# Another order of the experts' units in a two-layer decoder trunk with routed experts

## The chip, the cores and the metric

The kernel runs as one program on one core of a Trainium2 chip. The metric is the device time of one execution in microseconds, the median of several runs. All arithmetic is in float32.

## What is computed

Each of two layers mixes tokens with four attention variants, projects the result, adds it to its input, and then sends every token through two of 32 experts. The expert part of the reference, cut down:

```python
SEQ, D_MODEL, D_EXPERT = 1024, 1024, 256
N_GROUPS, EXPERTS_PER_GROUP, TOP_K, DEPTH = 4, 8, 2, 2

def hierarchical_moe(xn, w_rg, b_rg, w_re, b_re, w1, w3, w2):
    ...                                  # top-1 group, then top-2 experts inside it
    def expert_block(args):
        xb, e = args
        hid = jax.nn.silu(xb @ w1[e]) * (xb @ w3[e])
        return hid @ w2[e]
    ...

def hybrid_layer(x, ...):
    ...                                  # four kinds of attention
    h = x + mix @ w_o
    return h + hierarchical_moe(rmsnorm(h, norm2_g), ...)
```

One expert's weights are w1 and w3 (1024 x 256 each) and w2 (256 x 1024): three matrices of 1.05 MB. There are 1024 tokens and two experts for each, so 2048 rows of tokens in all, spread unevenly over 32 experts.

## The kernel before

**Units.** Once a layer's routing is known, the experts are ranked by how many tokens they have. The expert stage works through 21 *units* of 128 token rows. There are three kinds of unit, made by `plan_units`: two *fixed* ones (ranks 0 and 1, one expert each), sixteen that come in pairs (each has an expert of its own on 96 of its rows and shares a third expert with its partner on the other 32; in the diff such a pair is a "T"), and three *shared* ones (two small experts, 64 rows each; in the diff a "P"). Units are counted from 0, in the order in which they run.

**What one unit does.** On TensorE: the first product (line 1801: tokens times w1 and w3, 16 to 64 matmuls), the turning of the next unit's tokens (line 1785), the second product of the unit before (line 1816: hidden values times w2), the turning of the hidden values (line 1837). GpSimd gathers each unit's token rows from HBM ahead of it and scatters its results behind it (its queue is q0). ScalarE and VectorE empty the banks in between.

**Weights.** SBUF has room for five experts (`SETS`), kept in five sets. Ranks 0 to 3 and the first rank that comes up after them are loaded ahead. The other 27 experts are loaded into a set when the last unit that uses the set's expert is done with it. Call them load 1 to load 27, in the order in which units first need them. SyncE issues them on one queue (q1), by this loop, where `hm` is counted up at the end of a unit's first product and `ym` at the end of its second:

```python
for n in range(U):
    taken = [(c, expert(r)) for c, r in units[n].loads]
    if taken:
        sp.wait_ge(g.hm.sem, g.hm.at(done, n + 1))
    for c, e in taken:
        load_w13(c, e)
    if left:
        sp.wait_ge(g.ym.sem, g.ym.at(done, n))
    for c, e in left:
        load_w2(c, e)
    left = taken
```

So the *pair* w1, w3 of a load (2.10 MB, line 1546) goes out behind the first product of the unit that frees its set, and its w2 (1.05 MB, line 1550) behind the second product of that unit, one unit later. TensorE waits in `hidden(n)` for the pairs of a unit's experts and in `expert_rows(n)` for their w2. After unit 18's second product, layer 0 also loads the next layer's input weights into two of the sets (line 286), and SyncE waits for them before the layer ends (line 2194).

**Which unit needs which load.** Worked out from `plan_units`: with the order before, loads 1 to 27 are ranks 4, 19, 5, 6, 20, 7, 8, 21, 9, 26, 27, 10, 22, 11, 12, 23, 13, 14, 24, 15, 28, 29, 30, 31, 16, 25, 17. The shared units are units 10, 17 and 18. Unit 17 needs loads 21 and 22, unit 18 loads 23 and 24, unit 19 loads 25 and 26, unit 20 loads 26 and 27. The units 0 to 17 free 1, 1, 1, 2, 1, 2, 1, 2, 1, 2, 2, 1, 2, 1, 2, 1, 2, 2 sets; the last three free none that is filled again.

Of the kernel before, what the change touches and what calls it, by code (L numbers as in the profile page):

```python
# [30 lines left out]
P = 128  # L31
EPS = 1e-6
NEG = -1e30
HD = 64
# [1270 lines left out]
ALONE, FULL, AT_ONCE = 2, 18, 4  # L1305
# [1 line left out]
FIRST_KEY = 2.0 ** 18  # L1307
SETS = 5

SHARED_AFTER = (3, 6, 6)  # L1310


class Unit:
# [5 lines left out]

def plan_units(experts_n):  # L1320

    triples = (FULL - ALONE) // 2
    units = [Unit(f, [f], [[(0, P)]]) for f in range(ALONE)]
    quarters = [(q, q + QUARTER) for q in range(0, P, QUARTER)]
    shared = FULL + triples
    for i in range(triples):
        for n in range(2):
            f = ALONE + 2 * i + n
            units.append(Unit(f, [f, FULL + i], [quarters[:3], quarters[3:]]))
        for i_, after in enumerate(SHARED_AFTER):  # L1330
            if after == i:
                units.append(Unit(FULL + i_, [shared + 2 * i_, shared + 2 * i_ + 1], [[(0, HD)], [(HD, P)]]))
    assert shared + 2 * len(SHARED_AFTER) == experts_n
    needed = []
    for u in units:
        needed += [r for r in u.ranks if r not in needed]
    needed = list(range(AT_ONCE)) + [r for r in needed if r >= AT_ONCE]
    left_by = {r: max(n for n, u in enumerate(units) if r in u.ranks) for r in needed}
    place = {r: (c, 0) for c, r in enumerate(needed[:SETS])}
    first_loads, todo = [(c, r) for c, r in enumerate(needed[:SETS])], needed[SETS:]  # L1340
    for n, u in enumerate(units):

        u.sets, u.loads = [place[r] for r in u.ranks], []
        for r in u.ranks:
            if left_by[r] == n and todo:
                c, use = place[r]
                place[todo[0]] = (c, use + 1)
                u.loads.append((c, todo.pop(0)))
    assert not todo

    assert all(c >= 2 for u in units[-2:] for c, _ in u.sets)
    return units, first_loads


def route_signals(s):
# [35 lines left out]

    g.xz = sig("token_rows_zeroed", 0)
    units, first_loads = plan_units(E)
    U = len(units)
    even = [(U + 1) // 2, U // 2]
# [46 lines left out]
def route_experts(nc, s, g, layer):  # L1442
    NT, KT, D, R, NG, E, F = s.NT, s.KT, s.D, s.R, s.NG, s.E, s.F
    bk, pairs, ins = s.banks, s.bank_pairs, s.ins
    w = s.r_proj
    units, first_loads = plan_units(E)
    U = len(units)
    last_layer = layer == s.L - 1
# [809 lines left out]
```

## Time and profile before

| | us |
|---|---|
| median of 3 runs (lowest to highest) | 2030.53 (2027.88 to 2030.59) |
| the profiled execution, its own time | 2031.68 |
| span of its trace, first to last instruction | 2029.9 |
| TensorE busy in it | 1849.4 (91%) |
| expert stage of layer 0, first product of unit 0 to second product of unit 20 | 714.23 to 992.76 |
| expert stage of layer 1 | 1709.76 to 1988.58 |

The profiled execution is 1.15 us above the median of the runs and 1.8 us longer than its own span. Times inside it are counted from the first instruction. TensorE's busy share says little here: matmuls overlap, and a wait of a few microseconds is found only in the rows of the stretch where it stands.

### The profile page before, as it was taken

What the parts mean: (1) busy time and instruction counts of PE and PEld (TensorE: products, weight loads), DVE (VectorE), ACT (ScalarE), POOL (GpSimd) and SP (SyncE); (2) the same over time, 40 slices, a digit from 0 to 9 for tenths busy, and PEclk for the clock granted to TensorE, in tenths of its full rate; (3) what the DMA queues carried; (4) which work ended last, traced back from release to release, by engine and by line L of the source; (5) the groups of instructions that cost most, each with busy time, mean ns of one, the idle gap of its engine ahead of it and who ended that gap; (6) DMA issues with size and microseconds to landing.
All of it is one profiled execution on the core that took longest, in us unless ns stands there. A gap on an engine that the chain in (4) does not pass through costs nothing. (4 is left out here: it accounts for less than half of the span.)

```text
span 2029.9 us, 29200 instructions
## 1 busy us (share of the span) xinstructions
PE 1849.4 (91%) x11200; PEld 1015.6 (50%) x11200; DVE 712.6 (35%) x2085; ACT 555.0 (27%) x1313; POOL 327.2 (16%) x372
## 2 busy tenths in 40 slices
PE   7999998999899799998699999899998997999982
PEld 4555555676655443333255555567675554333321
DVE  0111115677534422222212221266773443222214
ACT  2121216655522201010121121366563221111100
POOL 0333321011100011111013332310200001111100
PEclk9999998999999799998899999999999997999986
DMA  7000010001081369999822110100204315899976
GB/s 259 11 21 11 0 39 14 1 25 71 25 313 63 136 256 417 423 416 405 299 84 83 42 52 0 52 2 1 95 2 173 121 53 197 347 421 422 418 325 263
DMA packets 92344, 322.58 MB, mean 159 GB/s; under 512 B 19760, under 2 KB 33712, under 8 KB 75824
## 3 DMA queue, kind: packets, MB, share of 16 engines
q1 hardware_dynamic: 70704, 271.92, 34.4%
q0 software_dynamic: 12096, 33.57, 4.2%
q10 hardware_dynamic: 9408, 15.23, 2.2%
q8 instruction: 91, 1.49, 0.3%
q14 instruction: 45, 0.37, 0.0%
HBM read 292.37 MB, written 38.80 MB: 163 GB/s over the span
## 5 line engine op out<-in xcount | busy, mean ns | idle before, releaser
L426 PE MATMUL banks<-r_win,r_tile 128*128 128x384 f32 (+3 forms) x1536 | 531.3, 505 | 8.3 <-DVE r_tile L564 4.5
L426 PEld LDWEIGHTS banks<-r_win,r_tile 128*128 128x128 f32 x1536 | 292.6, 192 | 225.7 <-issue 61.9
L1801 PE MATMUL banks<-r_win,r_proj 128*32 128x512 f32 (+2 forms) x1040 | 235.5, 609 | 22.8 <-DMA r_win<-in_w 18.5
L1649 PE MATMUL banks<-r_proj,r_tile 128*128 128x512 f32 x512 | 236.6, 604 | 0.2 <-DVE r_proj L2063 0.2
L1801 PE MATMUL banks<-r_proj 128*32 128x512 f32 (+1 forms) x1088 | 199.5, 601 | 7.0 <-DMA r_proj<-in_w 5.3
L1096 ACT ACTIVATE r_win<-r_win 128x256 f32<-128x256 f32 (+7 forms) x256 | 177.3, 695 | 29.0 <-DVE r_win L1168 20.7
L979 PE MATMUL banks<-r_win 64*128 64x512 f32 (+3 forms) x704 | 137.0, 509 | 19.6 <-DVE r_win L1140 10.3
L1649 PEld LDWEIGHTS banks<-r_proj,r_tile 128*128 128x128 f32 x512 | 92.4, 191 | 93.3 <-issue 92.8
L990 PE MATMUL banks<-fixed,r_win 128*128 128x128 f32 x984 | 132.4, 280 | 6.9 <-ACT r_win L1104 6.9
L990 PEld LDWEIGHTS banks<-fixed,r_win 128*128 128x128 f32 x984 | 106.2, 141 | 49.8 <-issue 43.3
L496 ACT ACTIVATE r_proj<-banks,rx 128x384 f32<-128x384 f32 (+1 forms) x80 | 48.1, 601 | 296.5 <-PE banks L426 296.5
L1007 PE MATMUL banks<-r_win,r_proj 128*64 128x128 f32 x1968 | 127.0, 278 | 1.5 <-DVE r_tile L1233 1.4
L2158 DVE SCALAR_TENSOR_TENSOR r_proj<-banks,rs,r_proj 128x256 f32<-128x256 f32 x42 | 20.3, 484 | 304.2 <-ACT r_proj L1895 304.2
L1801 PEld LDWEIGHTS banks<-r_win,r_proj 128*32 128x32 f32 (+2 forms) x1040 | 67.6, 122 | 116.6 <-issue 111.1
L597 DVE TENSOR_SCALAR r_proj<-banks,rl 128x256 f32<-128x256 f32 x16 | 7.7, 483 | 323.5 <-PE banks L447 323.5
L1104 ACT ACTIVATE r_win<-banks 128x512 f32<-128x512 f32 (+1 forms) x148 | 84.5, 571 | 132.2 <-PE banks L990 132.2
L1816 PE MATMUL banks<-r_win,r_proj 128*32 128x512 f32 (+2 forms) x520 | 116.1, 595 | 0.8 <-ACT r_proj L1900 0.8
L646 POOL TENSOR_TENSOR r_tile<-r_proj 128x512 f32<-128x512 f32 (+1 forms) x64 | 63.2, 987 | 321.8 <-ACT r_proj L496 294.3
L1007 PEld LDWEIGHTS banks<-r_win,r_proj 128*64 128x64 f32 x1968 | 106.2, 137 | 16.1 <-issue 12.2
L1816 PE MATMUL banks<-r_proj 128*32 128x512 f32 (+1 forms) x544 | 104.4, 617 | 5.2 <-DMA r_proj<-in_w 5.2
L1895 ACT ACTIVATE r_proj<-banks,rs 128x256 f32<-128x256 f32 x42 | 19.9, 475 | 316.5 <-PE banks L1801 316.5
L1801 PEld LDWEIGHTS banks<-r_proj 128*32 128x32 f32 (+1 forms) x1088 | 53.1, 111 | 93.9 <-issue 93.9
(229 smaller groups left out, 2091.5 us busy)
## 6 DMA issues: line engine op xcount, KB each, us to landing
r_win<-in_w SPq DMA_DIRECT2D x96, 1024.0 KB
r_proj<-in_w SPq DMA_DIRECT2D x78, 1024.0 KB
r_tile<-in_w SPq DMA_DIRECT2D x18, 1024.0 KB
r_win<-in_w_in SPq DMA_DIRECT2D x6, 1536.0 KB, 20.4
r_proj<-in_w_o SPq DMA_DIRECT2D x2, 4096.0 KB, 13.7
residual<-r_tile ACTq DMA_DIRECT2D x16, 512.0 KB, 2.9
out<-r_tile SPq DMA_DIRECT2D x16, 512.0 KB, 7.6
r_win<-expert_rows SPq DMA_DIRECT2D x16, 512.0 KB, 10.9
```

The source lines that it names most:

```text
L426: mm = pe.matmul(bk[b][:, 0:CHUNKS[c]], uT[j][:, k, :], w_ch[c][:, k, :], start=(k == 0), stop=(k == KT - 1))
L496: nc.scalar.activation(dst, bk[b][:, 0:(384 if c == 4 else CHUNKS[c])], ACT.Copy, scale=s.rx[:, j, 2:3]).then_inc(g.mo.sem, 1)
L646: nc.gpsimd.tensor_tensor(sqb[:, 512 * m:512 * m + w], pq, pq, ALU.mult).then_inc(g.sq.sem, 1)
L979: mm = pe.matmul(bk[2 * it.j + it.bank + c // 512][:, 0:cw], qT[x][rows, qb * P:(qb + 1) * P], kT[x][rows, at + c:at + c + cw], start=True ...
L990: mm = pe.transpose(bank[:, b * P:(b + 1) * P], weights[st.slot][:, (at + b) * P:(at + b + 1) * P], s.ident[:, :])
L1007: mm = pe.matmul(O[HD * it.j:HD * (it.j + 1), qb % HALF * P:(qb % HALF + 1) * P], pm[st.m][:, it.kb0 + b, v0:v0 + HD], pT[st.i % 2][:, (it ...
L1096: nc.scalar.activation(p, p, ACT.Exp, bias=top, scale=-1.0, accum_out=den[:, x, it.j, it.qb:it.qb + 1]).then_inc(g.ex.sem, 1)
L1104: nc.scalar.activation(pT[st.i % 2][:, at * P:(at + count) * P], ring_bank("w", (st.i, n))[:, 0:count * P], ACT.Copy).then_inc(g.ra.sem, 1)
L1649: mm = pe.matmul(bk[2 * (t % 2) + c][:, :], mix[t][:, k, :], s.w_o[:, k, 512 * c:512 * c + 512], start=(k == 0), stop=(k == KT - 1))
L1801: mm = pe.matmul(bk[2 + j][at, 0:2 * F].rearrange("p (c n) -> p c n", c=2), xT[j][:, k, at], w13[c][:, :, k, :], start=(k == 0), stop=(k = ...
L1816: mm = pe.matmul(bk[6 + b][at, :], hidT[j][:, k, at], w2[c][:, k, 512 * b:512 * b + 512], start=(k == 0), stop=(k == F // P - 1))
L2158: v.scalar_tensor_tensor(out=hid[j], in0=bk[2 + j][:, F:2 * F], scalar=slot_gates[:, col:col + 1], in1=sil[j], op0=ALU.mult, op1=ALU.mult) ...
```

## The change

The order of the units is written out as a string, and with it the shared units stand elsewhere. Nothing else is changed: the same 21 units, the same five sets, the same rules by which a set is freed and filled.

```diff
 SETS = 5
 
-SHARED_AFTER = (3, 6, 6)
+ORDER = "PTTPTTTTTPT"
...
 def plan_units(experts_n):
 
-    triples = (FULL - ALONE) // 2
     units = [Unit(f, [f], [[(0, P)]]) for f in range(ALONE)]
     quarters = [(q, q + QUARTER) for q in range(0, P, QUARTER)]
-    shared = FULL + triples
-    for i in range(triples):
-        for n in range(2):
-            f = ALONE + 2 * i + n
-            units.append(Unit(f, [f, FULL + i], [quarters[:3], quarters[3:]]))
-        for i_, after in enumerate(SHARED_AFTER):
-            if after == i:
-                units.append(Unit(FULL + i_, [shared + 2 * i_, shared + 2 * i_ + 1], [[(0, HD)], [(HD, P)]]))
-    assert shared + 2 * len(SHARED_AFTER) == experts_n
+    triples, shared = itertools.count(), itertools.count()
+    first_shared = FULL + (FULL - ALONE) // 2
+    for kind in ORDER:
+        if kind == "T":
+            i = next(triples)
+            for f in (ALONE + 2 * i, ALONE + 2 * i + 1):
+                units.append(Unit(f, [f, FULL + i], [quarters[:3], quarters[3:]]))
+        else:
+            i = next(shared)
+            units.append(Unit(FULL + i, [first_shared + 2 * i, first_shared + 2 * i + 1], [[(0, HD)], [(HD, P)]]))
+    assert sorted({r for u in units for r in u.ranks}) == list(range(experts_n))
```

The shared units are now units 2, 7 and 18. Loads 1 to 27 are ranks 27, 18, 4, 19, 5, 28, 29, 6, 20, 7, 8, 21, 9, 10, 22, 11, 12, 23, 13, 14, 24, 15, 30, 31, 16, 25, 17 (rank 26 is loaded ahead in place of rank 18). From load 23 on they are the ranks that they were, and units 18, 19 and 20 need loads 23 to 27 as before. The units 0 to 17 free 1, 1, 2, 1, 2, 1, 2, 2, 1, 2, 1, 2, 1, 2, 1, 2, 1, 2 sets.

Two places on SyncE show it; `r_win`, `r_proj` and `r_tile` are the buffers in which the sets lie, `in_w1`, `in_w3`, `in_w2` the matrices in HBM. All lines behind the edit move down by one.

First place, behind the first products of units 2 and 3 in layer 0, before: the pair of load 3, w2 of load 2, then the pairs of loads 4 and 5 and w2 of load 3.

```order
L1546 DMA r_proj<-in_w1 128x2048
L1546 DMA r_proj<-in_w3 128x2048
L1550 DMA r_win<-in_w2 128x2x1024
...
L1546 DMA r_proj<-in_w1 128x2048
L1546 DMA r_proj<-in_w3 128x2048
L1546 ISA
L1546 DMA r_tile<-in_w1 128x2048
L1546 DMA r_tile<-in_w3 128x2048
L1550 DMA r_proj<-in_w2 128x2x1024
```

The same place now: the pairs of loads 3 and 4 and w2 of load 2, then the pair of load 5 and w2 of loads 3 and 4.

```order
L1547 DMA r_tile<-in_w1 128x2048
L1547 DMA r_tile<-in_w3 128x2048
L1547 ISA
L1547 DMA r_win<-in_w1 128x2048
L1547 DMA r_win<-in_w3 128x2048
L1551 DMA r_win<-in_w2 128x2x1024
...
L1547 DMA r_proj<-in_w1 128x2048
L1547 DMA r_proj<-in_w3 128x2048
L1551 DMA r_tile<-in_w2 128x2x1024
```

What moved: the pair of load 4 stands one unit earlier, and its w2 with it.

Second place, behind the first products of units 16 and 17 in layer 0, before: the pairs of loads 24 and 25, w2 of load 23, then the pairs of loads 26 and 27 and w2 of load 24.

```order
L1546 DMA r_win<-in_w1 128x2048
L1546 DMA r_win<-in_w3 128x2048
L1546 ISA
L1546 DMA r_proj<-in_w1 128x2048
L1546 DMA r_proj<-in_w3 128x2048
L1550 DMA r_win<-in_w2 128x2x1024
...
L1546 DMA r_proj<-in_w1 128x2048
L1546 DMA r_proj<-in_w3 128x2048
L1546 ISA
L1546 DMA r_tile<-in_w1 128x2048
L1546 DMA r_tile<-in_w3 128x2048
L1550 DMA r_win<-in_w2 128x2x1024
```

The same place now: the pair of load 25 and w2 of loads 23 and 24, then the pairs of loads 26 and 27 and w2 of load 25.

```order
L1547 DMA r_proj<-in_w1 128x2048
L1547 DMA r_proj<-in_w3 128x2048
L1551 DMA r_win<-in_w2 128x2x1024 x2
...
L1547 DMA r_tile<-in_w1 128x2048
L1547 DMA r_tile<-in_w3 128x2048
L1547 ISA
L1547 DMA r_proj<-in_w1 128x2048
L1547 DMA r_proj<-in_w3 128x2048
L1551 DMA r_proj<-in_w2 128x2x1024
```

What moved: the pair of load 24 now goes out one unit earlier, behind unit 15, and w2 of load 24 stands ahead of the pair of load 26, where it stood behind that of load 27.

## Rows read from the trace of the kernel before

**Rows 1.** The page: the span, and GB/s moved in 40 equal slices.

```profile
span 2029.9 us, 29200 instructions
...
GB/s 259 11 21 11 0 39 14 1 25 71 25 313 63 136 256 417 423 416 405 299 84 83 42 52 0 52 2 1 95 2 173 121 53 197 347 421 422 418 325 263
```

**Rows 2.** Layer 0 by stretch: busy by engine, granted PE clock, DMA share, GB/s.

```profile
745.00:757.00 12.00, 12.00 (x87) 4.80 (x84) 3.31 (x8) 1.50 (x4) 2.03 (x2) 1.00 0.92 338
757.00:762.00 5.00, 5.00 (x44) 2.12 (x43) 1.85 (x4) 0.51 (x2) 1.02 (x1) 1.00 0.85 301
762.00:800.00 38.00, 38.00 (x338) 13.33 (x340) 11.28 (x29) 5.18 (x11) 6.09 (x6) 1.00 1.01 415
...
920.00:955.00 35.00, 26.42 (x178) 9.56 (x172) 6.68 (x16) 2.88 (x6) 4.57 (x5) 0.86 1.02 421
```

**Rows 3.** Layer 1 by stretch, the same columns.

```profile
1740.00:1752.00 12.00, 12.00 (x87) 4.84 (x86) 3.46 (x9) 1.50 (x4) 2.04 (x2) 1.00 0.88 327
1752.00:1757.00 5.00, 5.00 (x48) 1.78 (x50) 2.30 (x5) 0.69 (x2) 1.02 (x1) 1.00 0.88 314
```

**Rows 4.** TensorE's timeline, layer 0: start, duration, [idle before]; units 4, 5, 11, 18, 19, 20.

```profile
762.05 7.07 PE L1801 MATMUL banks<-r_win,r_proj 128*32 128x512 f32 x64
...
774.30 0.63 PE L1801 MATMUL banks<-r_proj 128*32 128x512 f32 x3
...
850.32 1.50 PE L1801 MATMUL banks<-r_proj 128*32 128x512 f32 x12 [2.41 <-DMA r_proj<-in_w]
...
951.14 9.08 PE L1801 MATMUL banks<-r_win,r_proj 128*64 128x512 f32 x32 [8.58 <-DMA r_win<-in_w]
...
965.40 1.92 PE L1801 MATMUL banks<-r_proj 128*32 128x512 f32 x16
...
977.45 0.63 PE L1801 MATMUL banks<-r_tile,r_proj 128*32 128x512 f32 x3
```

**Rows 5.** TensorE's waits in layer 1's expert stage: us in total, times, longest.

```profile
PE banks L1801 <- DMA r_win<-in_w: 11.6, 2, 9.9
...
PE banks L1801 <- DMA r_proj<-in_w: 2.9, 1, 2.9
```

**Rows 6.** The chain that ended last, layer 1: start, us; units 18, 19, 20.

```profile
1920.25 25.64 DMA r_win<-in_w
...
1946.12 9.93 PE banks L1801 x32
...
1961.31 7.00 PE banks L1801 x64
...
1973.34 7.00 PE banks L1801 x64
```

**Rows 7.** Stretches behind a wait, columns as in rows 2.

```profile
951.10:955.50 4.40, 4.36 (x12) 1.55 (x14) 0.00 (x0) 0.00 (x0) 0.00 (x0) 0.54 1.01 422
955.50:960.30 4.80, 4.80 (x23) 1.56 (x20) 0.00 (x0) 0.04 (x1) 0.00 (x0) 1.00 0.86 360
...
1845.20:1849.00 3.80, 3.79 (x24) 1.39 (x28) 0.00 (x0) 0.00 (x0) 0.00 (x0) 0.61 1.02 425
```

**Rows 8.** SyncE's issues in layer 0: start, duration; loads 1 and 2, 3, 4, 26.

```profile
724.23 10.32 SPq L1546 DMA_DIRECT2D r_win<-in_w  x4
...
745.31 0.97 SPq L1546 DMA_DIRECT2D r_proj<-in_w  x2
...
757.07 0.93 SPq L1546 DMA_DIRECT2D r_proj<-in_w  x2
...
937.50 2.56 SPq L1546 DMA_DIRECT2D r_proj<-in_w  x2
```

**Rows 9.** DMA traffic of 724 to 734, then of 880 to 937 us: packets, MB.

```profile
q1 hardware_dynamic: 288, 2.10, 55.1%
...
DMA packets 4860, 23.80 MB, mean 418 GB/s; under 512 B 746, under 2 KB 746, under 8 KB 3172
...
q1 hardware_dynamic: 3648, 20.54, 86.9%
```

## Prediction

> **What bounds the kernel now.** I read the page first: in its GB/s row [rows 1] two plateaus stand out, near 420 GB/s, slices 15 to 18 and 35 to 37. They are the expert stages of the two layers, and the change touches nothing else. Then I read the stages by stretch. From 762 us on, layer 0 moves 415 to 421 GB/s with the DMA engines fully busy, whether TensorE works all the time (762 to 800) or not (920 to 955) [rows 2]. Before that, at 745 to 762, it moves 338 and then 301; layer 1 has the same dip, 327 and 314 [rows 3]. Then TensorE's timeline: a unit takes 12.25 us where nothing is late (774.30 - 762.05), so unit 20 would begin 15 units behind unit 5, at 774.30 + 183.75 = 958.05. It begins at 977.45, so 19.4 us are lost in layer 0 [rows 4]. The waits for weights that show are 2.41 us at unit 11 and 8.58 at unit 18; in layer 1 the largest is 9.9 [rows 4, 5].
>
> Five sets do not change the arithmetic of supply. At 880 to 937 us, weights are 20.54 of 23.80 MB moved [rows 9], so 0.86 of 420 GB/s, 361 GB/s, goes to them, and an expert of 3.15 MB takes 8.7 us. A paired unit uses up 1.5 experts, 13.1 us of supply for 12.25 us of TensorE; a shared one two, 17.4 us. Both kinds are short of weights. The queue, not the order of needs, sets when the last loads land: the chain shows a transfer for unit 18 issued at 1920.25 that lands 25.64 us later [rows 6], most of it in line. So I count megabytes ahead of the loads that decide, and ask whether the line ever runs empty.
>
> **The change, part by part.** No instruction is added or removed on TensorE: the same 21 units, and a shared unit of 32 matmuls fills the same 7 us as a paired one of 64. What moves is the order of 81 transfers on one queue.
>
> *Start of the stage.* Load 1 is now needed by unit 2. Its pair goes out at 724.23 [rows 8], and 2.10 MB of weights, a whole pair, have moved by 734 [rows 9]. Unit 4 begins at 762.05, so unit 2 some 24 us earlier, at 738: covered by about 4 us, price nothing. With the cover gone, the wait would count in full at unit 2 but vanish in the queue's later lead over TensorE.
>
> *Unit 2 frees two sets instead of one.* The pair of load 4 goes out at about 745.3 instead of 757.07 [rows 8], into the dip. Filled to 420 GB/s, the dip would take (420 - 338) x 12 + (420 - 301) x 5 = 0.98 + 0.60 = 1.58 MB more in layer 0, and 1.12 + 0.53 = 1.65 MB in layer 1 [rows 2, 3]. That is 3.8 and 3.9 us of a full line. Below, the bound is nothing, if what limits the dip is not the want of issues. I take the middle between filling the first stretch alone and both, 1.3 and 1.4 MB, 3.1 and 3.3 us, since the stretch right behind shows that the rate can be held with gathers and scatters beside it. All later loads then stand that much further ahead.
>
> *End of the stage.* Load 24's pair, for unit 18, goes out behind unit 15 instead of 16. In line ahead of it stand 23 pairs either way, but w2 of loads 1 to 21 instead of 1 to 22: 1.05 MB less, 2.5 us at 420. Unit 18 can begin at 951.14 - 3.1 - 2.5 = 945.5, and in layer 1 at 1946.1 - 3.3 - 2.5 = 1940.3 [rows 4, 6]. That is the gain.
>
> *Where the stall goes.* Next is unit 19, which needs load 26. Ahead of its pair stand 25 pairs either way, but w2 of 1 to 24 instead of 1 to 23: 1.05 MB more. In the trace of before, that pair landed no sooner than the line allows: behind load 24's (951.1) came pair 25, w2 of 23 and pair 26, 5.24 MB, 12.5 us: 963.6. And no later than 965.40, when unit 19 began without a wait [rows 4]. Middle 964.5. In layer 1: 1945.9 + 12.5 = 1958.4, at the latest 1961.3 [rows 6], middle 1959.9. Now: 964.5 - 3.1 + 2.5 = 963.9, and 1959.9 - 3.3 + 2.5 = 1959.1. Unit 18 hands over 14.26 us behind its start in layer 0 (965.40 - 951.14) and 15.2 in layer 1 [rows 4, 6], so TensorE would be ready for unit 19 at 959.8 and 1955.5. It waits 4.1 and 3.6 us there. The wait is moved by one unit, not removed.
>
> *The clock behind that wait.* Unit 18's first product took 9.08 us instead of 7.07 [rows 4]: TensorE had stood idle for 8.58 us, and then ran 4.4 us at a granted 0.54, near the lower of its two levels (1.2 GHz), before it was back at 1.00 [rows 7]. A wait of 2.9 us in layer 1 also had 0.61 behind it [rows 5, 7]. Bounds for unit 19: nothing and 2.9 us (9.93 against 7.00 in layer 1 [rows 6]). I take 2.0, since waits of 3.6 and 4.1 us lie between 2.9 and 8.58, both of which lowered the clock.
>
> *Sum.* Unit 20 begins one unit, 12.05 us, and the clock's 2.0 behind unit 19: 963.9 + 14.05 = 977.95 against 977.45, +0.5. In layer 1: 1959.1 + 12.03 + 2.0 = 1973.1 against 1973.3, -0.2. Together +0.3. Stalls at units 9 to 17 cost nothing as long as the queue stays over 20 us deep, as it is [rows 6]: SyncE's next issue comes late, but the line does not run empty. Layer 0's exit waits for the next layer's input weights, issued behind unit 18's second product. The last two w2 go out earlier than before, since unit 17's second product is no longer held up; what that clears from the line is at most 1.05 MB, 2.5 us, and I take nothing, as the engines were not full at that point. Against the profiled execution the sum is 2031.68 + 0.3 = 2032.0; its own time is 1.15 above the median, so 2030.8 for a median.
>
> **A page that speaks against the middle term.** The Trainium skill, page "DMA: Bandwidth & Descriptors", section "Bandwidth", says that for transfers between HBM and SBUF the HBM side binds, at about 358 GB/s, though it also reports 425 for one core alone. The rows of this trace hold 415 to 421 for 190 us [rows 2]. By the page's lower figure the dip at 338 would be nearly full already, the early gain about 1.5 us instead of 3.1, the extra w2 2.9 us instead of 2.5, and the sum near +4. The rows decide for 420.
>
> **Rivals.** *A, the waits go.* If a load's landing hangs on when it is issued and not on what is ahead, load 24, issued 12 us sooner, lands before unit 18 is ready, no earlier stall is left, and unit 17's first product ends at 774.30 + 12 x 12.25 + 7.07 = 928.4. Pair 26 went out at 937.50 and landed by 965.4, 27.9 us [rows 4, 8]; from 928.6 that is 956.5, so unit 20 at 956.5 + 14.05 = 970.6, -6.9 in layer 0 and as much in layer 1: 2017. For it: the issue of load 24 lies on the chain [rows 6]. Against it: a full line in every stretch from 762 [rows 2].
>
> *B, the clock stays up at unit 19.* The sum loses 2 x 2.0 and becomes -3.7, up to 2.5 more if layer 0's exit gains: 2024.5 to 2027. For it: the waits are half of that at unit 18. Against it: the 0.61 behind 2.9 us [rows 7].
>
> *C, slower: the dip cannot be filled.* If 301 to 338 GB/s is all that the engines take there, with the gathers for the first units and small packets beside the weights, nothing comes sooner and the additional w2 ahead of load 26 is paid in full: +0.3 + 3.1 + 3.3 = +6.7, 2037.2. It decides from where the gain in the dip is under the w2's 1.05 MB. For it: the DMA share there is 0.85 to 0.92, not far from full [rows 2]. Against it: the same queue holds 415 right behind. The skill's figure above would act in this direction.
>
> **How the numbers follow.** A measurement of this kernel tells 0.2%, 4 us, from no change. The forecast, line full and one wait traded for another, has 0.52, all but a little of it within 4 us. A has 0.12. B has 0.18; two thirds of it fall beyond 4 us. C has 0.15, nearly all slower. The rest, 0.03, is an effect at the layers' ends that I do not see. Faster: 0.12 + 0.12 + 0.01 = 0.25; slower: 0.15; same: 0.60. The time is that of the forecast, 2030.8. The range takes in B and C, 2021 to 2037.5, and leaves out most of A; the forecast's own range, from the ends of the landing times and the clock, is 2026 to 2035.
>
> **What would show it.** Unit 18 should wait less and begin near 945.5 in layer 0, unit 19 should now show a wait for a weight transfer of 3 to 5 us, and begin near 964; unit 20 within 2 us of 977.5. The stretch 745 to 757 should rise to about 400 GB/s. The clock should fall behind unit 19's wait. I am wrong if unit 19 begins without a wait (A), if the dip stays at 338 (C), or if the rate on the plateau is no longer 420.

## The result and the profile after

The change makes the kernel slower by a third of a per cent. The 95% interval of the ratio does not contain 1, so the loss is clear of noise, and the time lies just above the top of the predicted range, 2037.5.

| | before | changed |
|---|---|---|
| median of the runs (lowest to highest) | 2030.53 (2027.88 to 2032.57, 5 runs) | 2037.89 (2034.12 to 2040.02, 5 runs) |
| ratio to before, 95% interval | | 1.0035 [1.0022, 1.0047], that is +4.5 to +9.5 us |
| profiled execution, span | 2029.9 | 2036.1 |

The page of the changed kernel, its span and its GB/s in 40 slices [rows 1]. The plateaus are about as high as before. Slices 14 and 34 (counted from 0, as in the prediction), where the stages begin, read 301 and 372 instead of 256 and 347. In part that is a shift of the slices: unit 2 begins 6.2 and 1.4 us nearer to their start than before. So the dip is read from stretches further down.

```profile
span 2036.1 us, 29196 instructions
...
GB/s 258 11 21 11 0 52 2 1 61 35 28 309 63 158 301 419 420 418 390 249 84 70 42 52 14 39 2 1 94 2 204 89 52 204 372 422 420 416 289 262
```

In this execution layer 0's stage begins 2.8 us sooner and layer 1's 2.9 us later than before, through parts that the change does not touch. So all starts below are counted from the start of unit 2, the first unit that the change alters. First the two rows of TensorE's timeline (start, duration) that fix it in the kernel before, then those of the changed kernel: units 2, 18, 19 and 20 in layer 0, the same in layer 1 [rows 4].

```profile
738.04 0.63 PE L1801 MATMUL banks<-r_proj 128*32 128x512 f32 x3
...
1732.45 0.63 PE L1801 MATMUL banks<-r_proj 128*32 128x512 f32 x3
```

```profile
733.99 0.64 PE L1802 MATMUL banks<-r_tile,r_proj 128*64 128x512 f32 x1
...
941.28 0.65 PE L1802 MATMUL banks<-r_win,r_proj 128*64 128x512 f32 x2 [3.17 <-DMA r_win<-in_w]
...
961.57 1.08 PE L1802 MATMUL banks<-r_proj 128*32 128x512 f32 x3 [7.95 <-DMA r_tile<-in_w]
...
976.24 0.63 PE L1802 MATMUL banks<-r_proj 128*32 128x512 f32 x3
...
1736.31 0.65 PE L1802 MATMUL banks<-r_win,r_proj 128*64 128x512 f32 x2
...
1943.52 0.65 PE L1802 MATMUL banks<-r_win,r_proj 128*64 128x512 f32 x2 [1.19 <-DMA r_win<-in_w]
...
1964.93 1.07 PE L1802 MATMUL banks<-r_proj 128*32 128x512 f32 x3 [9.07 <-DMA r_win<-in_w]
...
1979.67 0.63 PE L1802 MATMUL banks<-r_proj 128*32 128x512 f32 x3
```

The long wait has moved from unit 18 (8.58 and 9.9 us [rows 4, 5]) to unit 19 (7.95 and 9.07); of the old one 3.17 and 1.19 us are left at unit 18. Starts behind unit 2, layer 0 / layer 1:

| | unit 18 | unit 19 | unit 20 |
|---|---|---|---|
| before | 213.1 / 213.7 | 227.4 / 228.8 | 239.4 / 240.8 |
| changed | 207.3 / 207.2 | 227.6 / 228.6 | 242.3 / 243.4 |
| difference | -5.8 / -6.5 | +0.2 / -0.2 | +2.8 / +2.5 |

Unit 18 gains 6 us, unit 19 gains nothing, and unit 20 loses 2.5 to 2.8. The two losses add up to 5.4 us (2.84 + 2.54), inside the interval of +4.5 to +9.5. The span of this execution grew by 6.2; the other 0.8 lies outside the stretches from unit 2 to unit 20. Single executions can't settle it: from the end of layer 0's last second product to the start of layer 1's stage they take 717 to 724 us (717.0 before, 721.1 changed, but 717.4 with the changed order in run 4 and 719.7 with the old one in run 8).

The chain of waits that ended last, layer 1 (start, us): the issue of load 26's pair, its transfer, the first products of units 19 and 20 [rows 6]. Here the transfer on the chain is that of unit 19; before it was that of unit 18. Unit 19's first product takes 9.78 us, where it took 7.00.

```profile
1937.14 0.05 SPq L1547
...
1940.37 24.22 DMA r_win<-in_w
1964.59 0.34 issue
1964.93 9.78 PE banks L1802 x64
...
1979.73 5.27 PE banks L1802 x45
```

Stretches of the changed kernel behind its waits, columns as in rows 2 (the figure ahead of the last two is the granted clock) [rows 7]: unit 18 in layer 0 behind 3.17 us, unit 19 behind 7.95, unit 19 in layer 1 behind 9.07.

```profile
941.00:945.00 4.00, 3.72 (x18) 1.61 (x20) 0.00 (x0) 0.00 (x0) 0.00 (x0) 1.00 1.00 401
...
960.00:966.50 6.50, 4.93 (x24) 1.36 (x28) 0.00 (x0) 0.00 (x0) 0.00 (x0) 0.50 0.73 299
...
1963.00:1970.00 7.00, 5.07 (x24) 1.35 (x28) 0.00 (x0) 0.00 (x0) 0.00 (x0) 0.50 0.64 263
```

Behind the long waits TensorE ran at 0.50, its lower level (1.2 GHz), and behind the 3.17 us at 1.00.

Now the line. First the changed kernel by stretch, layer 0, at 0, 7, 19 and 24 us behind unit 2's start, and the 75 us from 140 us behind it on [rows 2]; then before, the first and the last two of the same stretches.

```profile
733.99:740.99 7.00, 7.00 (x33) 2.21 (x32) 2.79 (x5) 0.85 (x2) 1.33 (x1) 1.00 0.97 349
740.99:752.99 12.00, 12.00 (x86) 4.83 (x85) 3.34 (x8) 1.53 (x4) 2.02 (x2) 1.00 0.95 364
752.99:757.99 5.00, 5.00 (x28) 2.22 (x27) 1.89 (x4) 0.51 (x2) 1.02 (x1) 1.00 1.02 422
757.99:795.99 38.00, 38.00 (x331) 13.39 (x332) 11.27 (x29) 5.13 (x11) 6.09 (x6) 1.00 1.02 418
...
873.99:913.99 40.00, 38.46 (x343) 13.31 (x335) 11.60 (x29) 5.26 (x11) 6.59 (x7) 1.00 1.01 416
913.99:948.99 35.00, 31.83 (x254) 12.13 (x247) 6.76 (x17) 3.34 (x7) 4.54 (x5) 1.00 1.01 411
```

```profile
738.04:745.04 7.00, 7.00 (x65) 1.98 (x64) 2.80 (x5) 0.85 (x2) 1.32 (x1) 1.00 0.97 367
...
878.04:918.04 40.00, 40.00 (x350) 13.71 (x346) 10.22 (x25) 4.52 (x10) 6.08 (x6) 0.97 1.02 419
918.04:953.04 35.00, 26.42 (x191) 9.54 (x192) 8.05 (x21) 3.62 (x8) 5.06 (x5) 0.88 1.02 421
```

The second part of the dip is filled, 301 to 422. Of the first only a third is, 338 to 364, with the DMA engines 0.95 busy, and 18 GB/s are lost ahead of it. The gain is (349 - 367) x 7 + (364 - 338) x 12 + (422 - 301) x 5 = 0.79 MB (1.0 MB in layer 1 by the same sum). In those 75 us the changed kernel moves 3 and 10 GB/s less, and 0.47 MB of the lead is gone (0.41 MB in layer 1).

### The profile page after: what moved, and what is told of

Its sections match the earlier page's. It is cut to its first block and busy times, and to the rows that moved or that the text cites. A ratio compares the mean times of both kernels' runs of the same rounds, so it can differ in the third digit from the quotient of the medians.

```text
span 2036.1 us, 29196 instructions
## 1 busy us (share of the span) xinstructions
PE 1851.1 (91%) x11200; PEld 1016.8 (50%) x11200; DVE 712.7 (35%) x2085; ACT 554.6 (27%) x1313; POOL 327.0 (16%) x372
## 5 line engine op out<-in xcount | busy, mean ns | idle before, releaser
L1802 PE MATMUL banks<-r_win,r_proj 128*32 128x512 f32 (+2 forms) x1024 | 247.2, 601 | 8.8 <-DMA r_win<-in_w 4.4
L1802 PE MATMUL banks<-r_proj 128*32 128x512 f32 (+1 forms) x992 | 190.4, 618 | 21.7 <-DMA r_win<-in_w 9.1
L1817 PE MATMUL banks<-r_win,r_proj 128*32 128x512 f32 (+2 forms) x512 | 124.9, 606 | 3.9 <-issue 3.9
L1817 PE MATMUL banks<-r_proj 128*32 128x512 f32 (+1 forms) x496 | 98.6, 604 | 1.6 <-ACT r_proj L1901 1.6
## 6 DMA issues: line engine op xcount, KB each, us to landing
r_proj<-in_w_o SPq DMA_DIRECT2D x2, 4096.0 KB, 13.3
```

What stands on the lines that cost most here:

```text
L1802: mm = pe.matmul(bk[2 + j][at, 0:2 * F].rearrange("p (c n) -> p c n", c=2), xT[j][:, k, at], w13[c][:, :, k, :], start=(k == 0), stop=(k = ...
L1817: mm = pe.matmul(bk[6 + b][at, :], hidT[j][:, k, at], w2[c][:, k, 512 * b:512 * b + 512], start=(k == 0), stop=(k == F // P - 1))
```

## The experiments

Each is one edit of the changed kernel, or of the kernel before where that is said. Starts of units are given in us behind unit 2, layer 0 / layer 1. Two theories compete: *line* (the queue is full, a transfer lands when the megabytes ahead of it are moved; theory L of the expectations) and *issue* (it lands some 25 us behind its issue; theory I).

**1. Two w2 fewer ahead of load 26's pair.** SyncE issues w2 of loads 23 and 24 behind the pair of load 26 and ahead of that of load 27.

```diff
+if n == U - 5:
+    for c, e in taken:
+        load_w13(c, e)
+    held, left = left, taken
+    continue
+if n == U - 4:
+    load_w13(*taken[0])
+    sp.wait_ge(g.ym.sem, g.ym.at(done, n - 1))
+    for c, e in held:
+        load_w2(c, e)
+    load_w13(*taken[1])
+else:
+    for c, e in taken:
+        load_w13(c, e)
...
```

> The changed order, with one edit on SyncE: w2 of loads 23 and 24 go out behind the pair of load 26 and ahead of the pair of load 27, where they stood ahead of both. Theory L (a full line: what lands when is set by the megabytes ahead): pair 26 has 2.1 MB less ahead, so it lands 5.0 to 5.8 us sooner and unit 19 begins at about 956 instead of 961.6 in layer 0 and 1959.5 instead of 1964.9 in layer 1; w2 of 23 and 24 still come in time for unit 18's second product, some 8 us behind unit 19's start; pair 27 has the same ahead as it had. With the shorter wait the clock stays up or falls less. Unit 20 is 5 to 8 us sooner in each layer, the median 2022 to 2028, below that of before. Theory I (a transfer takes some 26 us from its issue whatever is ahead of it): no change, 2038.

Measured: 2022.64 (2018.26 to 2024.23), ratio to before 0.9956 [0.9942, 0.9970]. Unit 19 began 221.8 / 222.4 us behind unit 2, 5.8 and 6.2 sooner, unit 20 at 233.8 / 234.5. The chain in layer 1, where unit 2 begins at 1729.16:

```profile
1930.30 0.05 SPq L1547
...
1930.87 20.39 DMA r_win<-in_w
1951.26 0.34 issue
1951.60 7.07 PE banks L1814 x64
```

The pair goes out 201.1 us behind unit 2, as in the changed kernel (1937.14 - 1736.31 = 200.8), and lands at 222.1 instead of 228.3. So *line*: 6.2 us for two w2. The slow matmuls are gone too (7.07), in this execution; run 8 has another. Not all of the gain in layer 0 reaches the end. SyncE's first issue behind the wait for the next layer's input weights (line 345) stands 13.3 us behind the end of unit 20's second product, 10.0 in the changed kernel: 3.3 us go there.

**2. One w2 more ahead of it.** The w2 of load 25 goes ahead of the pairs of loads 26 and 27.

```diff
+if n == U - 4:
+    sp.wait_ge(g.ym.sem, g.ym.at(done, n))
+    for c, e in left:
+        load_w2(c, e)
+    left = []
 for c, e in taken:
```

> The change, with w2 of load 25 also issued ahead of the pair of load 26 (one w2 more ahead; nothing else moves). If the line decides, unit 19 and unit 20 begin 3.0 us later in each layer (230.6 and 231.6 us behind unit 2; unit 18 unmoved): 2044. If the landing hangs on the issue, it is later by as much as the issue is, the 5 to 6 us to unit 16's second product and behind it: 2048 to 2050. If neither, 2038.

Measured: 2043.96 (2041.91 to 2044.97), ratio 1.0070 [1.0057, 1.0084]; unit 19 at 230.8 / 231.1, so 3.2 and 2.4 later, unit 20 at 244.7 / 244.5. The chain in layer 1, unit 2 at 1741.46:

```profile
1949.72 0.05 SPq L1547
...
1951.55 20.63 DMA r_win<-in_w
1972.18 0.34 issue
1972.52 8.52 PE banks L1807 x64
```

The pair was issued 208.3 us behind unit 2, 7.4 later than in the changed kernel, and landed at 230.7, only 2.4 later. That rules out *issue* for this pair. With run 1, the four differences in unit 19's start give 2.9, 3.1, 3.2 and 2.4 us per w2, on average 2.9.

**3. TensorE awake through the wait.** 16 calls of matmuls into a bank that the first product overwrites stand ahead of unit 19's first product (run 3b: 7 calls).

```diff
+if n == U - 2:
+    pe.wait_ge(g.hd.sem, g.hd.at(done, n - 1))
+    for k in range(16):
+        pe.matmul(bk[2 + j][:, 0:2 * F].rearrange("p (c n) -> p c n", c=2), s.ident[:, :],
+                  w13[units[n - 1].sets[k % 2][0]][:, :, k % KT, :], start=True, stop=True)
```

> The changed order, with 16 matmuls of no use (128x512 into the bank that unit 19 fills next, some 6.9 us) that TensorE runs ahead of unit 19's first product, while it would stand idle for 7.95 and 9.07 us. If the 9.70 us of that product (7.07 elsewhere) are the price of the clock that falls in the wait, it takes 7.1 us now and unit 20 begins 2.6 us sooner in each layer: 2032 to 2033. If they have another cause, such as weights that come late or the traffic beside it, the product stays at 9.7 and the median at 2038 or above.

Measured: 2043.48 (2038.45 to 2046.08), ratio 1.0061 [1.0048, 1.0075]. The size of the filler was wrong: each call makes two matmuls, they took 13.8 us in layer 0 (951.76 to 965.59), more than the wait, and unit 19 began at 232.7 / 233.2. Its first product took 7.07 us, and unit 20 followed at 12.05. So it was made again, shorter:

> The change, with 7 calls (14 short matmuls into a bank that the first product overwrites, about 6 us by the filler of the run before) ahead of unit 19's first product, so that TensorE is at work during most of the wait of 8 to 9 us. If the clock behind the wait costs 2.6 us a layer: unit 19 begins where it does in the change (227.6 and 228.6 us behind unit 2), its first product takes 7.1 us instead of 9.7, unit 20 begins 12.05 us behind it instead of 14.7, and the time is 2037.9 - 5.2 = 2032.7. If the wait itself is all that counts, and the slow matmuls hide something else, the time stays at 2038.

Measured: 2033.11 (2030.78 to 2035.68), ratio 1.0012 [1.0002, 1.0021]: 4.8 us below the changed kernel, 5.2 expected. Unit 19 began at 227.3 / 228.7, as in the change, and unit 20 at 241.0 / 240.8. TensorE's timeline in layer 1, the filler and the start of unit 19's first product, then the granted clock there:

```profile
1954.78 6.17 PE L1798 MATMUL banks<-r_win,fixed 128*128 128x512 f32 x14
1963.75 0.63 PE L1807 MATMUL banks<-r_proj 128*32 128x512 f32 x3 [2.80 <-DMA r_win<-in_w]
...
1963.70:1970.80 7.10, 7.05 (x65) 2.43 (x65) 0.00 (x0) 0.00 (x0) 0.00 (x0) 1.00 0.55 226
```

In layer 1 the clock's price is shown apart from the landing: same start, no slow matmuls, unit 20 at 12.05 us behind unit 19 instead of 14.74. Layer 0 missed the expectation: 2.35 us of wait were left behind the filler, the first product still took 8.77 us, and unit 20 came 13.73 us behind unit 19 instead of 14.67.

**4. Load 4 held back.** Its pair goes out one unit later again, as before the change.

```diff
-taken = [(c, expert(r)) for c, r in units[n].loads]
+mine = units[n].loads
+if n == 2:
+    mine = mine[:1]
+if n == 3:
+    mine = units[2].loads[1:] + mine
+taken = [(c, expert(r)) for c, r in mine]
```

> The changed order, with the pair of load 4 held back by one unit on SyncE, so that up to unit 4 the queue gets the transfers of before again; the order of the units is that of the change. Theory L: the dip at 745 to 757 is back (about 340 GB/s instead of 401), everything behind lands 2.5 to 3.1 us later, units 18 and 19 begin that much later in each layer, and the median is 2043 to 2044. Theory E (what costs time is the early start of a shared unit and the early rush of loads, which hold up units 8 and 9 by 6.6 us): those stalls shrink and the median falls toward 2031. If the early issue is without effect on the end: 2038.

Measured: 2039.07 (2036.94 to 2042.1), ratio 1.0042 [1.0029, 1.0056]. Units 18, 19 and 20 began at 208.7 / 209.2, 228.8 / 229.9 and 243.7 / 244.1: 1.4 and 2.0, 1.2 and 1.3, 1.4 and 0.8 later than in the change. The dip is back, here at 7 and 19 us behind unit 2 in layer 0:

```profile
742.52:754.52 12.00, 12.00 (x86) 4.82 (x85) 3.34 (x8) 1.52 (x4) 2.02 (x2) 1.00 0.92 340
754.52:759.52 5.00, 5.00 (x28) 2.22 (x27) 1.88 (x4) 0.51 (x2) 1.02 (x1) 1.00 0.86 329
```

So the early pair does fill what is filled of the dip, and is worth 1.2 us at unit 19, not 3.

**5. The order of before with the late line of the change.** In the kernel before, w2 of load 22 is issued behind the pair of load 24, and w2 of load 24 ahead of that of load 26. The units keep their order.

```diff
+if n == U - 6:
+    for c, e in taken:
+        load_w13(c, e)
+    sp.wait_ge(g.ym.sem, g.ym.at(done, n))
+    load_w2(*left[0])
+    held, left = left[1], taken
+    continue
+if n == U - 5:
+    load_w13(*taken[0])
+    load_w2(*held)
+    load_w13(*taken[1])
...
+if n == U - 4:
+    sp.wait_ge(g.ym.sem, g.ym.at(done, n))
+    load_w2(*left[0])
+    for c, e in taken:
+        load_w13(c, e)
...
```

> The order of before, with only the line of transfers at the end as in the change: w2 of load 22 is issued behind the pair of load 24, and w2 of load 24 ahead of the pair of load 26. If the line decides, at 3.0 us a w2: unit 18 begins 3.0 us sooner (210.1 and 210.7 us behind unit 2), unit 19 now waits 4 to 6 us and begins at 228.6 to 230.4, the clock falls behind it, and unit 20 is 1 to 5 us later in each layer: 2033 to 2040, likeliest 2036. If it was the place of the shared units that cost the time, and not the line, nothing moves: 2030.5. If issue times decide, the later pair 26 (its issue now stands behind unit 16's second product, some 5 us) makes it 2035 to 2040 with unit 18 unmoved.

Measured: 2036.23 (2035.51 to 2039.08), ratio 1.0040 [1.0026, 1.0054]; units 18, 19 and 20 at 210.4 / 210.1, 229.1 / 228.7 and 243.6 / 243.5. TensorE's waits in layer 1's stage (us in total, times, longest):

```profile
PE banks L1824 <- DMA r_proj<-in_w: 7.3, 2, 4.4
PE banks L1824 <- DMA r_win<-in_w: 5.3, 1, 5.3
```

Without moving a unit, two w2 in other places make the same loss: a wait of 5.3 at unit 18 and one of 4.4 at unit 19.

**6. The stall in the middle.** In the change, unit 8's second product waits 3.9 us for w2 of load 9. Here w2 of loads 9 and 10 go ahead of the pairs of loads 11 and 12; first alone, then with edit 1.

```diff
+if n == 7:
+    sp.wait_ge(g.ym.sem, g.ym.at(done, n))
+    for c, e in left:
+        load_w2(c, e)
+    left = []
```

> The change, with w2 of loads 9 and 10 issued ahead of the pairs of loads 11 and 12 instead of behind them; nothing else moves. In the change unit 8's second product waits 3.9 us for w2 of load 9 and is slow behind it, and unit 9 takes 17.8 to 18.9 us instead of 12.25. That wait should go: unit 10 begins near 98 us behind unit 2 instead of 103.3 to 104.4. If a stall in the middle of the stage costs nothing while the line is full, units 18, 19 and 20 still begin within 0.7 us of where they do in the change (207.3, 227.6 to 228.6, 242.3 to 243.4) and the time stays at 2038. If the 5 us that TensorE gains there last, it is 2028 to 2033.

> The change with both: w2 of loads 9 and 10 ahead of the pairs of loads 11 and 12, and w2 of loads 23 and 24 behind the pair of load 26. If only the end of the line counts, unit 20 begins 233.8 to 234.5 us behind unit 2 as with the second edit alone, and the time is that of the second edit alone, 2022.6. If the middle stall counts too, up to 5 us less in each layer: 2013 to 2018.

Measured: alone 2036.66 (2034.74 to 2038.26), ratio 1.0029 [1.0017, 1.0041]; with edit 1, 2021.97 (2019.67 to 2028.56), ratio 0.9961 [0.9949, 0.9974]. Unit 8's stall went, and a wait of 2.93 us with slow matmuls came at unit 10, here in layer 1:

```profile
1838.42 1.08 PE L1807 MATMUL banks<-r_proj 128*32 128x512 f32 x3 [2.93 <-DMA r_win<-in_w]
```

Unit 10 began at 100.8 / 100.9 (98 expected), 2.4 to 3.7 sooner. Units 18 and 19 began within 0.7 us of where they do without the edit (207.0 / 207.9 and 227.6 / 228.2), unit 20 0.9 and 0.4 sooner. With edit 1, unit 20 is at 233.7 / 234.5, as with edit 1 alone. This stall in the middle of a full line costs next to nothing.

**7. The third shared unit earlier.** The order `PTTPTTTPTTT` puts it at unit 14.

```diff
-ORDER = "PTTPTTTTTPT"
+ORDER = "PTTPTTTPTTT"
```

> The order PTTPTTTPTTT: the same start as in the change (shared units at 2 and 7), but the third shared unit at 14 instead of 18, so that the last loads are those of paired units. Ahead of pair 26 stand w2 of loads 1 to 23, as before the change, not 1 to 24, and it goes out one unit sooner. Theory L: the early gain of 2.5 to 3 us per layer is kept and nothing is added ahead of pair 26; units 19 and 20 begin 2 to 4 us sooner than before the change in each layer, the median is 2022 to 2028. Theory E (the early shared unit costs): it stays at 2036 or above.

Measured: 2026.45 (2022.99 to 2030.44), ratio 0.9981 [0.9972, 0.9990]. One wait of 9.1 / 8.5 us at unit 15 and none at units 16 to 20; unit 20 at 236.2 / 237.7. TensorE's waits for weights in layer 0's stage:

```profile
PE banks L1802 <- DMA r_proj<-in_w: 9.1, 1, 9.1
PE banks L1817 <- issue: 3.9, 1, 3.9
```

Then the same order, with two w2 held back there by when they are needed:

```diff
...
+soon = [first_need[r] for c, r in units[n + 1].loads] if 9 < n < U - 1 else []
+held = [l for l in left if any(f <= first_need[l[1]] + 1 for f in soon)]
...
```

> The order with shared units 2, 7 and 14, and behind unit 9 a w2 is issued by when it is needed: w2 of loads 17 and 18 stand behind the pair of load 20 instead of ahead of it; nothing else in the line changes. If the line decides at 3.0 us a w2, the wait of 9 us at unit 15 falls by about 6 us and its slow matmuls go, but pairs 25 to 27 have the same megabytes ahead as without the hold, so a part of it comes back as a wait at unit 19 or 20: 2022 to 2026. If the waits were due to the place of the units alone, 2026.5 as without the hold.

Measured: 2033.02 (2029.77 to 2034.41), ratio 1.0011 [1.0002, 1.0020]: slower than without the hold, a miss. The wait at unit 15 fell to 2.6 and 2.8 us as expected, but another came at its second product, 9.5 us, in layer 0's stage:

```profile
PE banks L1825 <- issue: 13.4, 2, 9.5
...
PE banks L1810 <- DMA r_proj<-in_w: 2.6, 1, 2.6
```

That product needs w2 of load 20, which is issued behind the pairs of loads 22 and 23, with the hold or without. Without the hold, the late start of unit 15 had covered it: the product began at 195.7 / 197.2 without a wait, now at 197.4 / 197.9 behind one of 9.5 / 9.6. It was slow too, 4.94 and 6.52 us instead of 3.64, and the two make the 2.9 and 3.6 us by which unit 17 began later than without the hold, and all after it. I had counted the pairs and forgotten the w2 that follow.

**8. The order of before with its line put right.** In the kernel before, w2 of load 22 behind the pair of load 24, and w2 of load 23 behind that of load 26; and edit 1 again, on the same chip. The part for `n == U - 6` is that of run 5.

```diff
...
+if n == U - 5:
+    load_w13(*taken[0])
+    load_w2(*held)
+    load_w13(*taken[1])
+    held, left = left[0], taken
+    continue
+if n == U - 4:
+    load_w13(*taken[0])
+    load_w2(*held)
+    load_w13(*taken[1])
...
```

> The order of before, with the end of the line in the order in which the transfers are needed: w2 of load 22 behind the pair of load 24, and w2 of load 23 behind the pair of load 26. If the line decides at 2.9 us a w2: unit 18 begins 2.9 us sooner (210.2 and 210.8 us behind unit 2), still waits 5 to 6 us, the pair of load 26 lands 2.9 us sooner too, so unit 19 begins without a wait or with one under 1 us, 14.3 us behind unit 18, and unit 20 begins at 236.5 and 237.9: 2025. The changed order with its line put right (2022.6) is then worth 2 to 3 us more. If the reordering of the shared units is what is worth the gain, this stays at 2030.5.

> The change with w2 of loads 23 and 24 behind the pair of load 26, once more, on the same chip as the order of before with its line put right, so that the two can be compared: 2022.6 by the run before, 2 to 3 us below the other if the lead of the early pair and the earlier place of the second shared unit still count, equal to it if only the order of the last transfers does.

Measured: 2031.5 (2029.7 to 2035.86), ratio 1.0003 [0.9994, 1.0013]; edit 1 again 2023.21 (2016.94 to 2028.33), ratio 0.9965 [0.9952, 0.9977]. Unit 18 began at 210.2 / 210.1 and unit 19 without a wait at 224.3 / 224.0, both as expected. Unit 20 did not (242.2 / 239.4 instead of 236.5 / 237.9): unit 18's second product, L1838, now waits. Layer 0:

```profile
PE banks L1823 <- DMA r_win<-in_w: 5.6, 1, 5.6
...
PE banks L1838 <- DMA r_win<-in_w: 2.7, 1, 2.7
```

It needs w2 of load 24, which here stands behind the pair of load 27, as before the change, where unit 18's second product began no sooner than 235.5 / 236.9 and did not wait. Now it is ready sooner and waits until 235.2 / 235.4. Edit 1 has that w2 ahead of the pair of load 27. So the reordering alone is slower, this edit of the line in the old order is the same, and the reordering with edit 1 gains 7 to 8 us. That the gain needs the new order is not shown: w2 of load 24 can go ahead of the pair of load 27 in the old order too (run 5 issues it there), and with load 23's behind the pair of load 26 that was not tried.

In layer 1 of edit 1's trace this time unit 19 began at 223.3 and its first product was slow again, 8.77 us, so unit 20 began at 237.0, 2.6 later than in run 1. TensorE's timeline there:

```profile
1949.24 0.63 PE L1814 MATMUL banks<-r_proj 128*32 128x512 f32 x3 [2.73 <-DMA r_win<-in_w]
```

## Why the prediction was wrong

The mechanism was right. The line is full, the waits go by megabytes ahead, and the one at unit 18 is traded for one at unit 19. What failed is the size of three terms of the sum, the early gain most of all, and each error made the forecast too short. Some figures below are landings, the last completion of a transfer in the trace's record of its semaphore; those of pairs that a unit waited for stand 0.2 to 0.4 us ahead of that unit's start.

*Unit 18, "945.5" and "1940.3".* The number came out, forecast -5.6 and -5.8 us, measured -5.8 and -6.5, but not by its two terms, so part of it is luck. The early gain was smaller than forecast: 1.4 and 2.0 here by run 4. The w2 that no longer stands ahead of load 24 was worth 2.7 and 3.6 in run 5, not 2.5. The two make 4.1 and 5.6; the other 1.7 and 0.9 us stay open.

*Early gain, "3.1 and 3.3 us".* This is the step that failed most. The prediction took the middle between filling the first part of the dip alone and both. The second part was filled, the first by a third, and that gave 0.79 and 1.0 MB, not 1.3 and 1.4; 0.47 and 0.41 MB of it were lost again in the late stretches. Held back (run 4), load 4 costs 1.2 and 1.3 us at unit 19. The pair of load 25, which has the same transfers ahead of it in both orders, landed 218.2 and 218.4 us behind unit 2 before, 216.6 and 217.0 now, 1.6 and 1.4 sooner; run 4 puts it back to 218.0 and 218.8. Short by 1.9 and 2.0 us, by run 4.

*An extra w2 ahead, "2.5 us later".* 2.9 (runs 1 and 2). I divided 1.05 MB by 420 GB/s, the rate of all queues. The same prediction says that 361 GB/s go to weights [rows 9], and 1.05 / 361 is 2.9. In the changed kernel's 941 to 961 us, just ahead of unit 19, weights are 7.34 of 7.98 MB, 367 GB/s (all queues, then SyncE's):

```profile
DMA packets 1625, 7.98 MB, mean 399 GB/s; under 512 B 214, under 2 KB 214, under 8 KB 1088
...
q1 hardware_dynamic: 1366, 7.34, 92.0%
```

So the price fits the rate that is left to the weights: 32 GB/s of the 420 went to GpSimd's queue there, and 21 were not moved at all. Short by 0.4 us. By the figure of the Trainium skill, page "DMA: Bandwidth & Descriptors", section "Bandwidth", about 358 GB/s from HBM, an estimate of this price is 2.9 as well. This trace does not agree with that figure as a limit: the line ran at 411 to 422 GB/s from 753 to 949 us.

*The clock, "2.0".* 2.6 and 2.7: unit 20 began 14.67 and 14.74 us behind unit 19, against 12.05. Run 3b took all of it away in layer 1 and 0.9 us in layer 0. The wait was 7.95 and 9.07 us, not 4.1 and 3.6. For one part, unit 18's first product ran at the full clock behind 3.17 and 1.19 us: it handed over after 961.57 - 7.95 - 941.28 = 12.34 us, not 14.26 and 15.2, so TensorE was ready 2 to 3 us sooner, only to wait longer. For the other part, the pair landed later than forecast. Short by 0.6 and 0.7.

Added to the forecast of +0.5 and -0.2, these make +3.4 and +2.9; measured +2.8 and +2.5. A fourth term was off the other way. Load 26's pair before the change, which the prediction let unit 19 use from 964.5 and 1959.9, the middle between two bounds, landed at 963.64 and 1958.18, near the lower ones. With about 0.35 us from a landing to the first matmul that is 0.5 and 1.4 us sooner, and the sums are +2.9 and +1.5. Layer 0 comes out; 1.0 us of layer 1 stays open.

*Terms put at nothing.* They held. Unit 2 did not wait. Layer 0's exit was unchanged: line 345's first issue stood 25.5 us behind that of the input weights before, 25.6 now. *Stalls at units 9 to 17 cost nothing* held (run 6). The list of waits in the prediction left out one of 3.61 us at unit 11's second product in layer 0, which enters no term.

*Rivals.* A is out (run 2: issue 7.4 us later, landing 2.4). B is out: the clock fell. C's time, 2037.2, was near. As a mechanism it is half right at most: the first part of the dip stayed two thirds unfilled with the engines 0.95 busy, but the second was filled, and making the dip again (run 4) cost time. Why the plateau falls from 421 to 411 GB/s in the last of these stretches, with the DMA engines as busy as before, stays open; nothing was tried on it.

## What to carry to other kernels

Where a queue is full, write down for each waiting transfer the megabytes ahead of it, and price them at the rate that this queue gets, not at the rate of all queues. When units are reordered, sort the tail of the queue by when each transfer is needed, the second halves of the loads included: here two w2 behind one pair turned +7 us into -8. A wait that shrinks hands the time to the next transfer in line, so follow the sum to the last unit and to the exit behind it, and keep TensorE's clock apart as a term of its own. Check a sum term by term: a number that comes out, as unit 18's did, does not show that its terms were right.

## What the runs showed that I had not expected

Waits of two to three and a half microseconds lower TensorE's clock at some times and not at others. First products took 8.4 to 8.8 us behind 2.35 (run 3b, layer 0), 2.9 and 3.4 (unit 16 in run 1), and 7.1 behind 2.5 and 2.7 (unit 19 in run 1), 2.80 (run 3b, layer 1) and 3.17 (the change, unit 18). The place does not decide it: unit 19 of the same kernel in layer 1 took 7.07 us behind 2.71 in run 1, and 8.77 behind 2.73 when it was run again. Behind 4.4 us and more they were slow each time. What decides between the two is not shown.

A pair issued while the line is full lands 20 to 24 us behind the issue of its second half, with about 400 GB/s moving meanwhile (a mean of 399 from 941 to 961 us in the changed kernel); when it is issued hardly matters (runs 1 and 2). The Trainium skill, page "DMA: Bandwidth & Descriptors", section "Two DMAs through the same engine are not ordered", says that within one queue of one DMA engine descriptors start in order. The landings here agree, 2.9 us for each 1.05 MB put ahead.
